# Up projection of a feed-forward block with the weights stationary, and attention masks added ahead of time

### Which function is being tuned?

```python
def swiglu(h, w1, w3, w2):
    return (jax.nn.silu(h @ w1) * (h @ w3)) @ w2      # w1, w3: 1024 x 2816, w2: 2816 x 1024

for l in range(2):
    x = x + 0.5 * swiglu(rmsnorm(x, g_ff1[l]), w1_ff1[l], w3_ff1[l], w2_ff1[l])
    p = rmsnorm(x, g_mix[l]) @ w_in[l]
    ...  # A: differential attention, B: 8 heads, neighbourhood of 16 columns on a 64-wide
    ...  # grid with a bias per offset, C: dilated attention; 12 pairs of heads in all
    x = x + (sum of sigmoid(g_i) * (branch_i @ W_br_i)) @ w_o[l]
    x = x + 0.5 * swiglu(rmsnorm(x, g_ff2[l]), w1_ff2[l], w3_ff2[l], w2_ff2[l])
return rmsnorm(x, g_final)
```

### What does the change do?

In all chunks but the first of each block the up units now have the weights as the stationary operand, and x^T moves: 512 columns for the high weight part (x's high and low part lie side by side in one tile `xT`), 256 for the low weight part. The order is contraction block outside, column block inside, so that the products go round banks 4 to 7, one bank for each 128 of the 512 weight columns. The outcome has hidden columns on the partitions, so h needs no transpose. Each bank's second half (the part with x's low part) is copied out by ScalarE and added to the first half by VectorE; w1's half is multiplied with a row of inverse norms, made by a small product, silu runs without a scale, and the factor left over goes to the residual. Chunk 0 keeps its form, in banks 0 and 1, with its transposes in bank 2. All eight neighbourhood biases of both layers are masked by GpSimd during the first feed-forward block, stored to device memory, and loaded masked in the mixing stages.

```diff
-        xTh = sb("xTh", [P, KC, S], F32R)
-        xTl = sb("xTl", [P, KC, S], F32R)
+        xT = sb("xT", [P, KC, 2, S], F32R)
+        xTh, xTl = xT[:, :, 0, :], xT[:, :, 1, :]
...
+            def store_masked(j):
+
+                sp.wait_ge(bias_masked, j + 1)
+                sp.dma_start(masked[j, :, :], bias[:, j % 2, :, :, :].rearrange("p m t k -> p (m t k)")).then_inc(masked_stored, 16)
...
                 if b == BB:
-                    for half in range(2):
...
+                    sp.dma_start(bias[:, ring, :, :, :].rearrange("p m t k -> p (m t k)"), masked[l * BLK + blk, :, :]).then_inc(bias_landed[ring], 16)
                     return
...
+                    for j in range(DEPTH * BLK):
+                        pool.wait_ge(bias_landed[j % 2], 32 * (j // 2 + 1))
...
+                        pool.tensor_tensor(tiles, tiles, every, ALU.add).then_inc(bias_masked, 1)
...
+            def h_to_hi(l, f, c, down_done=None):
+                act.wait_ge(gated, n_later(l, f, c))
+                if down_done is not None:
+                    act.wait_ge(unit_used, down_done + CREDIT)
+                act.activation((hTh_last if down_done is None else hTh)[:, :, :], h[:, :, :], ACT.Copy).then_inc(h_hi, 1)
...
+            def copy_halves(l, f, c, u, i):
+                for blk in range(BLK):
+                    if blk == 0:
                         act.wait_ge(half_done, n_unit(l, u, i))
-                    else:
+                    if blk == 2:
                         act.wait_ge(unit_used, n_unit(l, u, i) + CREDIT)
-                    act.activation(silu[:, t, :], bank[ab + t][:, 0:FC], ACT.Silu, scale=rstd[:, 0, t:t + 1]).then_inc(silu_done, 1)
+                        act.wait_ge(h_split, n_chunk(l, f, c - 1))
+                    part = slice(blk % 2 * S, (blk % 2 + 1) * S)
+                    act.activation((h_flat if blk >= 2 else silu_flat)[:, part], bank[4 + blk][:, S:2 * S], ACT.Copy).then_inc(half_copied, 1)
+
+            def later_silu(l, f, c):
+                act.wait_ge(a_scaled, n_scaled_a(l, f, c))
+                act.activation(silu_flat, silu_flat, ACT.Silu).then_inc(silu_done, 1)
...
                     to_hi(l, u + 3, i)
-                    gates_silu(l, f, c, u + 1, i, ab)
+                    copy_halves(l, f, c, u + 1, i)
+                    later_silu(l, f, c)
                     to_hi(l, u + 4, i)
                     if last:
-                        h_to_hi(l, f, c, last=True)
+                        h_to_hi(l, f, c)
                     to_hi(l, u + 5, i)
...
+                def up_columns(c, u, i, a, first=False):
...
+                    steps = [(k, blk) for k in range(4) for blk in range(BLK)]
+                    for k, blk in steps:
...
+                        if a == 0 and k == 0 and not first:
+                            pe.wait_ge(summed, n_summed(l, f, c - 1, blk))
+                        w = slice(k * 512 + blk * P, k * 512 + (blk + 1) * P)
+                        both = xT[:, 4 * a + k, :, :].rearrange("p a s -> p (a s)")
+                        ends = a == 1 and k == 3
+                        if not ends:
+                            pe.matmul(bank[4 + blk][:, :], whi[:, s, w], both, start=a == 0 and k == 0, stop=False)
+                        last = pe.matmul(bank[4 + blk][:, 0:S], wlo[:, s, w], xT[:, 4 * a + k, 0, :], start=False, stop=False)
+                        if ends:
+                            last = pe.matmul(bank[4 + blk][:, :], whi[:, s, w], both, start=False, stop=True)
+                        if (k, blk) == (3, 1):
+                            last.then_inc(half_done, 1)
+                    last.then_inc(unit_used, 1)
...
+                def row_of_rstd():
...
+                    for t in range(TILES):
+                        w = slice(t * P, (t + 1) * P)
+                        last = pe.matmul(bank[3][:, w], ff_ones, ff_diag[:, w], start=True, stop=True)
...
-                def chunk(c, u, i, last=False):
-                    up(c, u, i, 0)
-                    turn_h(c - 1)
-                    up(c, u + 1, i, 1)
-                    down(c - 1, u + 2, i, False, False, before_last=last)
+                def chunk(c, u, i):
+                    up_columns(c, u, i, 0)
+                    up_columns(c, u + 1, i, 1)
+                    down(c - 1, u + 2, i, False, False)
...
+            def sum_halves(l, f, c):
+
+                for blk in range(BLK):
+                    dve.wait_ge(half_copied, n_summed(l, f, c, blk))
+                    part = slice(blk % 2 * S, (blk % 2 + 1) * S)
+                    sums = (h_flat if blk >= 2 else silu_flat)[:, part]
+                    dve.tensor_tensor(sums, bank[4 + blk][:, 0:S], sums, ALU.add).then_inc(summed, 1)
+                dve.wait_ge(summed, n_summed(l, f, c, 1))
...
+                dve.tensor_tensor(silu[:, :, :], silu[:, :, :], row, ALU.mult).then_inc(a_scaled, 1)
+
+            def gate_later(l, f, c):
+                dve.wait_ge(silu_done, n_later(l, f, c))
+                dve.wait_ge(summed, n_summed(l, f, c, 3))
+                dve.tensor_tensor(h_flat, h_flat, silu_flat, ALU.mult).then_inc(gated, 1)
...
     # VectorE, a chunk of the block
+                    sum_halves(l, f, c)
                     if last:
+                        gate_later(l, f, c)
                         h_to_lo(l, f, c, last=True)
                     to_lo(l, u + 4, i)
                     if not last:
+                        gate_later(l, f, c)
                         to_lo(l, u + 5, i)
```

More of the change, by code:

```diff
@@ L114, in build @@
         h = sb("h", [P, TILES, FC])
+        h_flat, silu_flat = (part[:, :, :].rearrange("p a b -> p (a b)") for part in (h, silu))
         rms_row, rms_diag = h[:, 0, :], h[:, 1, :]
@@ L212, in n_chunk, with n_first, n_later, n_summed @@
             return l * (2 * CHUNKS) + c + (f * CHUNKS + 1)
-        def n_gated(l, f, c, t):
-            return l * (4 * CHUNKS) + c * 2 + (2 * f * CHUNKS + t + 1)
+        def n_first(l, f, t):
+            return (2 * l + f) * (CHUNKS + 1) + t + 1
+        def n_later(l, f, c):
+            return c + ((2 * l + f) * (CHUNKS + 1) + 2)
+        def n_summed(l, f, c, blk):
+            return c * BLK + ((2 * l + f) * (CHUNKS - 1) * BLK - BLK + blk + 1)
+        def n_scaled_a(l, f, c):
+            return c + (2 * l + f) * (CHUNKS - 1)
         def n_probs_turned(l, s, m):
@@ L223, in n_bias @@
         def n_bias(l, s):
-            per = {BC: 2, BB: 2, BA: 1}
-            return l * (16 * sum(per[q // 4] for q in range(s % 2, PAIRS, 2))) + 16 * sum(per[q // 4] for q in range(s % 2, s + 1, 2))
+            per = {BC: 2, BB: 1, BA: 1}
+            return 16 * DEPTH * BLK + l * (16 * sum(per[q // 4] for q in range(s % 2, PAIRS, 2))) + 16 * sum(per[q // 4] for q in range(s % 2, s + 1, 2))
         def o_turns(b, half):
@@ L255, in load, with load_unmasked @@
                 sp.dma_start(raw[:, slot_of(u), :], stream[l * UNITS + i * SLOTS + u, :, :]).then_inc(raw_landed[slot_of(u)], 16)
+            def load_unmasked(j):
+                l, blk, ring = j // BLK, j % BLK, j % 2
+                if j >= 2:
+                    sp.wait_ge(masked_stored, 16 * (j - 1))
+                for half in range(2):
+                    row = (half * B_HEADS + 2 * blk) * RPB_ROWS
+                    src = bass.AP(rpb.tensor, row * RPB_PITCH, [[2 * B_HEADS * RPB_ROWS * RPB_PITCH, DEPTH], [1, GRID_W],
+                                                                [RPB_PITCH, 2 * RPB_ROWS], [1, GRID_W]])
+                    sp.dma_start(bias[64 * half:64 * half + 64, ring, :, :, :].rearrange("p m t (r c) -> p (m t r) c", c=GRID_W),
+                                  src[l]).then_inc(bias_landed[ring], 16)
+            def store_masked(j):
+                sp.wait_ge(bias_masked, j + 1)
+                sp.dma_start(masked[j, :, :], bias[:, j % 2, :, :, :].rearrange("p m t k -> p (m t k)")).then_inc(masked_stored, 16)
             def load_bias(l, s):
@@ L295, in _ @@
                     load(l, u)
+                    if l == 0 and u in MASK_AT:
+                        j = MASK_AT.index(u)
+                        if j >= 1:
+                            store_masked(j - 1)
+                        if j < DEPTH * BLK:
+                            load_unmasked(j)
                 sp.wait_ge(t5_stored, 16)
+                sp.wait_ge(masked_stored, 16 * DEPTH * BLK)
                 load_bias(l, 0)
@@ L317, in _ @@
         def _(pool):
+            pool.memset(ff_ones, 1.0).then_inc(ff_ones_set, 1)
             pool.memset(minus_half[:, :], -0.5).then_inc(half_set, 1)
@@ L364, in _ @@
                     inverse_rms(l, 0)
+                if l == 0:
+                    pool.wait_ge(mask_landed, 16)
+                    for j in range(DEPTH * BLK):
+                        pool.wait_ge(bias_landed[j % 2], 32 * (j // 2 + 1))
+                        tiles = bias[:, j % 2, :, :, :].rearrange("p m t k -> p (m t) k")
```

(135 more changed lines are left out.)

43 lines of the change are left out of this document (15 added, 28 removed).

### What did one profiled run look like?

How to read it: one execution, slowest core, us unless ns; L and a number is a source line. 1 busy time by engine, 2 the same in 40 slices (tenths; PEclk the granted TensorE clock), 3 DMA queues, 4 the chain that set the end, 5 groups by cost and what they waited for, 6 DMA issues and landing times.

```text
span 1296.5 us, 16746 instructions
## 1 busy us (share of the span) xinstructions
PE 1282.9 (99%) x6707; PEld 1083.4 (84%) x6707; DVE 789.7 (61%) x1015; ACT 622.2 (48%) x749; POOL 40.5 (3%) x53
## 2 busy tenths in 40 slices
PE   8999999999999999999999999999999999999998
PEld 6888889998788888888888888899987888888886
DVE  6455546446997864555475445655479887655444
ACT  6434444435766454344454443443377554534443
POOL 0200000000200000000000000000003000000000
PEclk9999999999999999999999999999999999999999
DMA  8555545564845445555455555465557445555551
GB/s 288 209 178 188 192 166 192 195 216 140 218 126 179 166 182 198 179 184 192 167 190 195 193 179 181 160 210 192 183 186 208 127 163 195 186 187 194 191 178 52
DMA packets 57051, 236.74 MB, mean 183 GB/s; under 512 B 21104, under 2 KB 27504, under 8 KB 30248
## 3 DMA queue, kind: packets, MB, share of 16 engines
q1 hardware_dynamic: 55856, 234.44, 52.7%
q10 hardware_dynamic: 1112, 1.57, 0.4%
q0 software_dynamic: 32, 0.02, 0.0%
HBM read 234.94 MB, written 1.07 MB: 182 GB/s over the span
## 4 chain that ended last, share of the span: by engine, by line
PE 92%; DVE 5%; issue 1%; ACT 1%; DMA 0%; POOL 0%; POOLq 0%; ACTq 0%; DVEq 0%
PE bank L598 29%; PE bank L600 29%; PE bank L599 29%; DVE wlo L964 1%; PE bank L695 1%; DVE probs L1233 1%; PE bank L667 1%; PE bank L851 1%; DVE pTl L1187 1%; PE bank L865 1%; DMA params<-in_params 0%; DVE hTl_last L1085 0%; DVE hTl L1190 0%; DVE sneg L1160 0%; ACT whi L396 0%
## 5 line engine op out<-in xcount | busy, mean ns | idle before, releaser
L964 DVE TENSOR_TENSOR wlo<-raw,whi 128x2048 fp32r<-128x2048 f32 x209 | 478.5, 2291 | 295.3 <-ACT whi L396 295.1
L396 ACT ACTIVATE whi<-raw 128x2048 fp32r<-128x2048 f32 x209 | 398.9, 1910 | 259.8 <-PE bank L600 257.8
L598 PE MATMUL bank<-whi,xTh 128*128 128x512 f32 x1072 | 424.8, 396 | 0.0
L600 PE MATMUL bank<-whi,xTl 128*128 128x512 f32 x1072 | 418.3, 390 | 0.0
L599 PE MATMUL bank<-wlo,xTh 128*128 128x512 f32 x1072 | 417.6, 390 | 0.0
L600 PEld LDWEIGHTS bank<-whi,xTl 128*128 128x128 f32 x1072 | 201.2, 188 | 43.0
L598 PEld LDWEIGHTS bank<-whi,xTh 128*128 128x128 f32 x1072 | 201.4, 188 | 40.4 <-issue 0.9
L599 PEld LDWEIGHTS bank<-wlo,xTh 128*128 128x128 f32 x1072 | 201.6, 188 | 39.6
L598 PE MATMUL bank<-whi,hTh 128*128 128x512 f32 x320 | 124.9, 390 | 0.0
L600 PE MATMUL bank<-whi,hTl 128*128 128x512 f32 x320 | 124.6, 389 | 0.0
L599 PE MATMUL bank<-wlo,hTh 128*128 128x512 f32 x320 | 124.5, 389 | 0.0
(11 more groups left out here) (144 smaller groups left out, 1128.2 us busy)
## 6 DMA issues: line engine op xcount, KB each, us to landing
raw<-in_stream SPq DMA_DIRECT2D x209, 1024.0 KB, 4.7
bias<-t_rows SPq DMA_DIRECT2D x24, 256.0 KB, 6.5
bias<-in_rpb SPq DMA_DIRECT2D x16, 256.0 KB, 5.9
raw<-in_stream SPq DMA_DIRECT2D x11, 256.0 KB, 7.0
x<-in_x SPq DMA_DIRECT2D x4, 256.0 KB, 5.8
gate<-in_g_final ACTq DMA_DIRECT2D x1, 512.0 KB, 3.7
out_y<-nat SPq DMA_DIRECT2D x1, 512.0 KB, 2.7
raw<-in_stream ACTq DMA_DIRECT2D x1, 256.0 KB, 3.8
```

The source lines that it names most:

```text
L396: act.activation(whi[:, s, :], raw[:, s, :], ACT.Copy).then_inc(hi_ready, 1)
L598: pe.matmul(dst, sh, mh, start=start, stop=False)
L600: return pe.matmul(dst, sl, mh, start=False, stop=stop)
L964: dve.tensor_tensor(wlo[:, s, :], raw[:, s, :], whi[:, s, :].bitcast(F32), ALU.subtract).then_inc(unit_split, 1)
```

### How fast was the old version?

| what | value |
|---|---|
| median of three runs | 1299.23 us |
| the profiled execution | 1298.48 us, its span 1296.5 us |
| granted TensorE clock, mean | 0.998 |
| TensorE busy | 1282.9 us (99%), 6707 matmuls |
| VectorE busy | 789.7 us (61%) |
| ScalarE busy | 622.2 us (48%) |
| GpSimd busy | 40.5 us (3%) |
| conversion of a unit on ScalarE (L396), on VectorE (L964) | 1.91 us, 2.29 us each |
| silu, 128x256, ScalarE (L434); gate, 128x256, VectorE | 0.47 us; 0.48 us each |
| transposes of h (L695) | 4 in a group, 0.60 us from first start to last end |
| mask added to a bias on GpSimd (L373) | 8 times, median 2.40 us |
| share of the chain that ended last | PE 92%, DVE 5%, ACT 1%, issue 1% |
| mixing stage, turns of probabilities in the chain (L851, x8) | at 314.50, 370.72 and 379.62 us |

### What did the forecast say?

TensorE, busy 99% of the span, was taken to bound the feed-forward stages. 1299.2 + 8.5 - 17.7 + 1.4 + 3.5 - 6 = 1289 us, range 1282 to 1296 us.

### What happened to the run time?

Run time stayed within half a per cent, down by 0.15%.

The changed kernel takes 1296.71 us (median of 20 runs, 1295.16 to 1298.12) where the kernel before takes 1298.24 us (20 runs beside it, 1296.16 to 1299.91): a ratio of 0.9985, with a 95% interval of 0.9978 to 0.9992. It is faster, by 1.5 to 2 us.

A forecast was written before the change was run, and what follows sets the result against it.

The forecast's parts named there:

- The price of the new up units: Feed-forward up units: 5.55 us instead of 5.45 us each, about 0.107 us more in 80 units, +8.5 us.
- The transposes: Feed-forward chunks: ten of eleven transposes of h per block go, 0.44 us each, 40 times, -17.7 us.
- The row of inverse norms: Feed-forward blocks: two small added products per block, +1.4 us.
- The stall before the last down unit: End of feed-forward blocks: 0.85 us of stall in three blocks and some delayed residuals, +3.5 us.
- The chain of copies, sums, scale, silu and gate in ordinary chunks: Behind an up pair: runs in series, hidden by over 16 us of TensorE work in down unit and next up pair.
- The rival: Feed-forward chunks: the chain holds TensorE up 0.5 us in each of 40, masking gives nothing: 1315 us; slower given 0.06.
- The masking: Mixing stages: VectorE on the chain, slowed by GpSimd's masks; 16 us if all eight cost 2 us, counted as -6 us.

The follow-up runs named there:

- the order bank by bank: The changed kernel with column block outside and contraction block inside, so a bank's eight products follow one another; 1295.80 us against 1299.04 us, ratio 0.9977.

### Why was the prediction wrong?

The kernel is only 1.5 to 2.9 us faster because the masks added ahead save 4.7 us and the new up projection, which was forecast to save 4.3 us (17.7 saved, 8.5, 1.4 and 3.5 paid), costs 1.8 us. The main cause: its 512-column and 256-column matmuls alternate, and a 512-column matmul that follows a narrower one misses its pace. The pair takes 0.353 us, not the 0.347 us that the two paces of before add up to. With nothing changed but the order in an up pair (sixteen wide ones, the 32 narrow ones, sixteen wide ones) a chunk fell from 16.75 to 16.55 us and the kernel from 1296.17 to 1289.72 us. The four blocks have 40 such chunks at 0.20 us each, 8 us by the traces; the spans of the two profiled executions differ by 7.7 us and the medians by 6.5 us.

Step by step:

- **The price of the new up units, wrong.** The forecast took the 512-column pace from a stretch of nothing but 512 columns, the 256-column pace from a stretch of nothing but 256 columns, and added them: 5.55 us a unit, +8.5 us in all (the paces as rounded there give 0.104 us a unit and 8.3 us, which changes nothing). Measured is 5.66 us a unit (half of what a chunk of 16.75 us leaves beside a down unit of 5.44 us) against 5.44 before, +17.3 us. This term was forecast at half its size, and it is the largest part of the miss: 8.8 us too low, of which the other terms give some back. A warning stood in the trace of the kernel before. Behind the transposes, which are 128 columns wide, the 512-column matmuls from 163.88 to 165.04 have five gaps in 1.16 us, 0.232 each, before they settle at 0.227:

```profile
163.56 0.48 PE L598 MATMUL bank<-whi,xTh 128*128 128x512 f32 x1
163.88 0.39 PE L599 MATMUL bank<-wlo,xTh 128*128 128x512 f32 x1
164.11 0.40 PE L600 MATMUL bank<-whi,xTl 128*128 128x512 f32 x1
...
165.04 0.39 PE L598 MATMUL bank<-whi,xTh 128*128 128x512 f32 x1
165.26 0.39 PE L599 MATMUL bank<-wlo,xTh 128*128 128x512 f32 x1
```

- **The transposes, right.** Taken away they were to save 0.44 us each, -17.7 us. The chunk of before, 16.80 us, less its three units of 5.44 us leaves 0.48 us (the slower matmuls behind the transposes are in it), and 40 times that is -19.4 us. It was set against the term above and little more than paid it.
- **The row of inverse norms, about right.** In the opening block it takes 0.54 us (29.66 to 30.20), in each of the other three 0.37 us: 1.6 us, where 1.4 was forecast.
- **The stall before the last down unit, right in kind, too large.** It was to cost 0.85 us in three blocks and delay residuals, 3.5 us in all. The timeline of the changed kernel has it, with the weight conversion on ScalarE (L436) ahead of the last split, as it was described:

```profile
190.22 1.90 ACT L436 ACTIVATE whi<-raw 128x2048 fp32r<-128x2048 f32 x1
190.35 0.69 DVE L1120 TENSOR_TENSOR h<-h,silu 128x512 f32<-128x512 f32 x1 [0.70 <-ACT silu L494]
...
192.03 0.61 ACT L472 ACTIVATE hTh_last<-h 128x512 fp32r<-128x512 f32 x1
...
192.67 0.69 DVE L1095 TENSOR_TENSOR hTl_last<-h,hTh_last 128x512 fp32r<-128x512 f32 x1 [1.63 <-ACT hTh_last L472]
...
192.91 0.39 PE L664 MATMUL bank<-whi,hTl 128*128 128x512 f32 x1
...
193.51 0.47 PE L662 MATMUL bank<-whi,hTh_last 128*128 128x512 f32 x1 [0.20 <-DVE hTl_last L1095]
```

  The matmuls at 192.91 and 193.51 are 0.60 us apart instead of 0.23, and the stretch from the last down unit but one to the next turn of x is as long as before (8.67 and 8.64 us) although it lost a group of transposes. That is some 0.5 us in each of three blocks. In the last block the stretch from the same down unit to the end of the program became 0.23 us shorter (17.58 and 17.81 us) instead of 0.48, which adds 0.25 us: 1.8 us in all.
- **The chain of copies, sums, scale, silu and gate in ordinary chunks, right.** It hides behind the down unit and the next up pair. The rival, in which it holds TensorE up by 0.5 us in every chunk, did not come: TensorE is busy without a gap through all nine chunks.
- **The masking, right in mechanism, 6 us forecast and 4.7 us measured.** It is the part that makes the kernel faster. In the mixing stages GpSimd's mask (2.4 us each) stretched VectorE's operations while VectorE set the end. With the masks added ahead and the up projection left as it was, the kernel took 1294.31 us against 1299.04 us; with the new up projection and the masks put back into the mixing stages it took 1300.82 us, slower than the kernel before (1299.06 us). In the first feed-forward block the same eight masks cost nothing: with the masking alone the chunks stayed at 16.80 us.

With the measured sizes (columns +17.3, transposes -19.4, row +1.6, last chunk +1.8, masking -4.7) the sum is -3.4 us. The change was timed twice, and the medians gave -1.5 us (1296.71 against 1298.24 us) and -2.9 us (1296.17 against 1299.06 us); the intervals of the two ratios overlap (0.9978 to 0.9992 and 0.9968 to 0.9987).

The Trainium skill, TensorE: Matmul & The Clock Gate, section Back-to-back issue gap, states a gap of N/2.4 + 2.5 ns for a single matmul (an estimate by this formula is 216 ns at 512 columns and 109 ns at 256), and that in a stream of weight loads and matmuls the spacing is set by both, pipelined, with 131 ns at 512 columns. The steady gaps measured here, where every matmul has a weight load of its own, are 227 and 120 ns: somewhat above the formula and far above the figure for the stream. No run here separates what the weight load adds.

On the masks, the Trainium skill, SBUF — State Buffer, section SBUF: two separate sides, states that VectorE and GpSimd share a pair of ports by an exclusive lock, held for the whole instruction, so that the loser blocks; it names VectorE operations with two inputs from SBUF among those that need the pair, beside a GpSimd operation that reads SBUF. The trace of the kernel before agrees: a VectorE operation of 0.33 us with two such inputs lasted from 344.26 to 346.65 while GpSimd's mask lasted from 343.96 to 346.36.

### What carries over to other kernels?

The pace of wide matmuls read from a uniform stretch, 0.227 us, was not kept in a stream that mixes widths, 0.236 us: look at what follows a narrower matmul in the trace, and put all wide ones together and all narrow ones together, across units where the accumulation allows it (32 narrow ones in a row passed at 0.120 us here). A change that gives with one hand (transposes) and takes with the other (more instructions) should be tried in parts, since the difference of two large terms magnifies an error in either; here the masking alone was faster than the whole. GpSimd's masks paid off in a stage where VectorE has slack, although their results then took a trip through device memory.

### What was not expected of the hardware?

- A narrower matmul has an after-effect on the wide ones behind it. Gaps between the starts of matmuls in ns, averaged over 36 up pairs, where the widths are grouped in fours:

```
behind a down unit   512: 227 227 227 227   256: 113 119 120 120
contraction block 2  512: 233 236 228 233   256: 117 119 117 117
contraction block 3  512: 235 233 236 224   256: 118 120 120 120
```

  Four wide ones are not enough to get back to 227. With sixteen wide ones behind the 32 narrow ones the gaps are 233, 236, 228, 232 and 231, and 227 from the sixth on. In the alternating order the gap behind a wide one is 232 to 241 (227 behind the very first) and behind a narrow one 113 to 120. What in TensorE does this stays open: the kernels tell that it isn't the bank (0.03 us a chunk) and isn't the operands' roles, not what it is.
- Three of the eight profiled executions of this study have a piece of some 3.4 us at the 1.2 GHz level in their opening (granted clock 0.50 to 0.51 from 9.7 to 13.1 us): the change as first profiled, the masking alone (whose opening is the one of before), and the order bank by bank. Ahead of it TensorE had done its warming matmuls, transposes and three matmuls with waits for x between them. The same changed kernel profiled again had no such piece, and its opening was 1.3 us shorter.
